# One woven weight stream for merge, output projection, MLP and the next layer's input projection

**Profiler page.** One profiled execution on the slowest core, in us unless ns is written; L12 is line 12 of the kernel. 1 busy time (PEld: TensorE's weight loads), 2 busy tenths in 40 slices (PEclk: granted clock), 3 DMA queues, 4 the chain that ended last, 5 costly groups with the idle time before them and its releaser, 6 DMA issues. The chain is left out here.

```text
span 5052.3 us, 52994 instructions
## 1 busy us (share of the span) xinstructions
PE 4256.2 (84%) x20559; PEld 3571.4 (71%) x20559; DVE 2675.7 (53%) x4260; ACT 1603.2 (32%) x2636; POOL 617.1 (12%) x397
## 2 busy tenths in 40 slices
PE   7995794579899898999879878598998977767998
PEld 5883693468888898999858635477876863446886
DVE  3223674549888766777632256644333225655343
ACT  2221222323556653332222115233222211613322
POOL 0000001000455753434100000000000000000000
PEclk9997896789999999999989978799999988878999
DMA  3442004333578789999634310132323421022232
GB/s 110 146 140 82 1 1 130 109 109 118 190 264 290 264 311 323 338 326 321 230 99 145 105 60 1 37 132 75 100 83 113 147 80 60 1 75 94 92 98 78
DMA packets 333853, 691.49 MB, mean 137 GB/s; under 512 B 24067, under 2 KB 89091, under 8 KB 332332
## 3 DMA queue, kind: packets, MB, share of 16 engines
q1 hardware_dynamic: 256380, 466.98, 28.4%
q0 software_dynamic: 36864, 134.23, 7.8%
q10 hardware_dynamic: 40368, 87.04, 4.5%
HBM read 583.04 MB, written 105.14 MB: 136 GB/s over the span
## 5 line engine op out<-in xcount | busy, mean ns | idle before, releaser
L310 DVE TENSOR_TENSOR in_w_low<-in_w,in_w_high 128x512 fp32r<-128x512 f32 x344 | 214.5, 686 | 650.8 <-ACT in_w_high L304 650.8
L354 PE MATMUL ps<-xn_high,in_w_high 128*128 128x512 f32 x1056 | 414.7, 393 | 51.0 <-DVE in_w_low L310 51.0
L1699 PE MATMUL ps<-xn_p_high,pe_w_high 128*128 128x384 f32 (+1 forms) x1152 | 413.9, 359 | 47.8 <-DVE pe_w_low L1889 47.4
L354 PE MATMUL ps<-xn_high,in_w_low 128*128 128x512 f32 x1056 | 414.0, 392 | 0.0
L354 PE MATMUL ps<-xn_low,in_w_high 128*128 128x512 f32 x1056 | 413.5, 392 | 0.0
L1699 PE MATMUL ps<-xn_p_high,pe_w_low 128*128 128x384 f32 (+1 forms) x1152 | 403.1, 350 | 0.0
L1699 PE MATMUL ps<-xn_p_low,pe_w_high 128*128 128x384 f32 (+1 forms) x1152 | 402.2, 349 | 0.0
L1889 DVE TENSOR_TENSOR pe_w_low<-pe_w_raw,pe_w_high 128x2048 fp32r<-128x2048 f32 x136 | 333.0, 2449 | 118.9 <-ACT pe_w_high L1806 118.5
L1806 ACT CAST pe_w_high<-pe_w_raw 128x2048 fp32r<-128x2048 f32 x136 | 259.1, 1907 | 363.5 <-DMA pe_w_raw<-in_peer_v 216.3
L1729 PE MATMUL ps<-pe_far_hidden_high,pe_w_high 128*128 128x384 f32 x1024 | 347.9, 340 | 26.2 <-DVE pe_near_hl L2015 26.1
L304 ACT CAST in_w_high<-in_w 128x512 fp32r<-128x512 f32 x344 | 187.5, 617 | 567.8 <-DMA in_w<-in_w_in 564.7
(11 more groups left out here) (534 smaller groups left out, 9371.7 us busy)
## 6 DMA issues: line engine op xcount, KB each, us to landing
in_w<-in_w_in SPq DMA_DIRECT2D x86, 1024.0 KB, 6.1
pe_w_raw<-in_peer_uT SPq DMA_DIRECT2D x64, 1024.0 KB, 7.4
pe_w_raw<-in_peer_v SPq DMA_DIRECT2D x64, 1024.0 KB, 7.3
dram_pf<-in_out ACTq DMA_DIRECT2D x33, 1024.0 KB, 8.3
mlp_w<-in_w_up SPq DMA_DIRECT2D x32, 1024.0 KB, 5.4
mlp_w<-in_w_down SPq DMA_DIRECT2D x32, 1024.0 KB, 5.0
dram_peer_hidden<-pe_rings_r ACTq DMA_DIRECT2D x64, 384.0 KB, 5.2
dram_peer_gates<-pe_near_gate_out SPq DMA_DIRECT2D x6, 4096.0 KB, 18.3
```

The lines of the kernel that those rows point to most:

```text
L310: dve.tensor_tensor(lo[:, s, c, :], raw[:, s, c, :], hi[:, s, c, :].bitcast(F32), ALU.subtract).then_inc(lo_done, 1)
L354: last = pe.matmul(k.ps[:, 4 * parity + q, :], a, b, start=(i == 0 and c == 0 and p == 0), stop=(i == upg - 1 and c == UC - 1 and p == 2))
L1699: last = pe.matmul(ps[:, q, 0:n], w[:, s, at], xp[:, 4 * i + c, 0:n], start=(i == 0 and c == 0 and p == 0), stop=(i == 1 and c == 3 and p ...
```

**Timings so far.**

| quantity | before |
|---|---|
| time, median of 3 runs | 5045.87 us (5044.41 to 5066.97) |
| profiled execution, its own time | 5054.12 us |
| profiled execution, span | 5052.3 us |
| TensorE (PE) busy | 4256.2 us, 84% |
| VectorE (DVE) busy | 2675.7 us, 53% |
| ScalarE (ACT) busy | 1603.2 us, 32% |
| GpSimd (POOL) busy | 617.1 us, 12% |
| mean granted TensorE clock | 0.912 of full speed |

**Computes.**

```python
for l in range(DEPTH_2):
    h = rmsnorm_2(x, norm_mix_g[l])
    proj = h @ w_in[l]
    (c_q, c_kv, k_pe, sb_q, sb_k, sb_v, r_q, r_k, r_v, r_g, gate_logits) = jnp.split(proj, splits, axis=-1)
    ...
    branches = jnp.stack([y_a, y_b, y_c], axis=2)
    up = jnp.einsum('bsnw,nwd->bsnd', branches, w_branch[l])
    gates = jax.nn.sigmoid(gate_logits.reshape(B, S, N_BRANCH, D_MODEL))
    x = x + jnp.einsum('bsnd,bsnd->bsd', gates, up) @ w_out[l]

    h = rmsnorm_2(x, norm_mlp_g[l])
    x = x + jnp.square(jax.nn.relu(h @ w_up[l])) @ w_down[l]
```

**Change tried.**

- Merge, output projection, MLP and (in the first layer) the input projection of the second layer become one function, `layer_tail`, in one block. All their weight units go through one stream of three slots; a unit is split by one instruction of 2048 elements per partition on ScalarE and one on VectorE (the first unit in four pieces), and the low part is written over the raw weights.
- Each engine's program is several tracks, merged into one fixed order by the planned times that the tracks yield (`weave` sorts by them; the instructions still wait on semaphores).
- The norms inside the stream multiply the matmul's input by the gain alone; squares are made on ScalarE and added on GpSimd, TensorE sums the columns once, and the reciprocal root is multiplied in when results leave PSUM: behind the ReLU in the MLP, at the eviction in the input projection.
- The latent projection and the rope key become groups of the stream.
- The first three weight units load during the last block of retention.
- The two layers are written out instead of looped, and tiles lie at fixed addresses.

```diff
-def turn_and_split(k, name, tile, hi, lo):
+def turn_and_split(k, name, tile, hi, lo, early=()):
     turned, hi_done, lo_done = k.sem(name + "_y_turned"), k.sem(name + "_y_hi"), k.sem(name + "_y_lo")
     with k.nc.Block() as block:
+        if early:
+            load_early(k, name, block, early)
...
+class Flow:
+    def __init__(self, k, name, raw, lo, hi, loads, start):
+        self.raw, self.lo, self.hi, self.loads, self.start = raw, lo, hi, loads, start
+        self.landed = [k.sem(f"{name}_w_landed{s}") for s in range(SLOTS)]
+        self.w_hi, self.w_lo, self.used = k.sem(name + "_w_hi"), k.sem(name + "_w_lo"), k.sem(name + "_w_used")
+    def load(self, sp, early):
+        for u in range(early, len(self.loads)):
+            yield self.start(u - 2)
+            if u >= SLOTS:
+                sp.wait_ge(self.used, u - SLOTS + 1)
+            sp.dma_start(self.tile(self.raw, u), self.loads[u]).then_inc(self.landed[u % SLOTS], 16)
...
+    def split_high(self, act, early):
+        for u in range(len(self.loads)):
+            yield self.start(u - 1) - 1.5 if u else -1.0
+            if u >= early:
+                act.wait_ge(self.landed[u % SLOTS], 16 * ((u - early_fill(u, early)) // SLOTS + 1))
+            for hi, raw in zip(self.pieces(self.hi, u), self.pieces(self.raw, u)):
+                act.copy(hi, raw).then_inc(self.w_hi, 1)
+    def split_low(self, dve):
+        for u in range(len(self.loads)):
+            yield self.start(u - 1) + 1.5 if u else 0.0
+            made = self.pieces_before(u)
+            for lo, raw, hi in zip(self.pieces(self.lo, u), self.pieces(self.raw, u), self.pieces(self.hi, u)):
+                made += 1
+                dve.wait_ge(self.w_hi, made)
+                dve.tensor_tensor(lo, raw, hi.bitcast(F32), ALU.subtract).then_inc(self.w_lo, 1)
...
+    def high(self, act):
+        for c in range(NC_D):
+            yield self.at(c) + 1.2
+            if c == 0:
+                if self.outer:
+                    act.wait_ge(self.gain_mixed, 1)
+                else:
+                    act.wait_ge(self.gain_in, 16)
+            act.wait_ge(*self.ready(c))
+            act.activation(self.xh[:, c, :], self.k.resid[:, c, :], ACT.Copy, scale=self.gain[:, c:c + 1]).then_inc(self.x_hi, 1)
...
+    def sums(self, pool):
+        for c in range(NC_D):
+            for o in range(self.rounds):
+                n = c * self.rounds + o
+                yield self.at(c) + 4.0 + (8.0 if self.outer else 0.0)
+                pool.wait_ge(self.squared, n + 1)
+                acc, sq = self.acc[o], self.sq[n % len(self.sq)]
+                if c == 0:
+                    pool.tensor_copy(acc, sq).then_inc(self.pooled, 1)
+                else:
+                    pool.wait_ge(self.pooled, n - self.rounds + 1)
+                    pool.tensor_tensor(acc, acc, sq, ALU.add).then_inc(self.pooled, 1)
...
+    def low(self, dve):
+        for c in range(NC_D):
+            yield self.at(c) + 2.2
+            dve.wait_ge(self.x_hi, c + 1)
+            dve.scalar_tensor_tensor(self.xl[:, c, :], self.k.resid[:, c, :], self.gain[:, c:c + 1], self.xh[:, c, :].bitcast(F32),
+                                     ALU.mult, ALU.subtract).then_inc(self.x_lo, 1)
...
+    def column_sums(self, pe, banks, free, at, turned):
+        yield at
+        pe.wait_ge(self.pooled, NC_D * self.rounds)
+        free(pe)
+        for o in range(self.rounds):
+            last = pe.matmul(banks[o], self.k.ones[:, :], self.acc[o], start=True, stop=True)
...
+    def evict_dve(self, dve):
+        ps = self.k.ps
+        for g, (kind, _, _) in enumerate(self.groups):
+            if self.evicted_by_act(g):
+                continue
+            for q in range(self.outs(g)):
+                yield self.when(g, q)
+                if g == 0 and q == 0:
+                    dve.wait_ge(self.norm.done, 12 if self.norm.outer else 2)
+                s, fill = self.slot(g)
+                if q == 0 and self.stores(g) and fill:
+                    dve.wait_ge(self.stored[s], 16 * fill)
+                self.done(dve, g, q)
+                bank = ps[:, self.sets[g % 2] + q, :]
+                if kind == FEATURE:
+                    dve.tensor_tensor(self.out[:, s, q, :], bank, self.norm.rstd, ALU.mult).then_inc(self.drained_v, 1)
...
+def layer_tail(k, name, at, branches, w_branch, w_o, w_up, w_down, gates, gain_dram, raw, early, entry=None):
+    nc, ps = k.nc, k.ps
+    sem = lambda n: k.sem(name + "_" + n)
+    nb, HB = len(branches), NC_D
+    B = FF // D
+    MERGE, OUT, UP, DOWN = "merge", "out", "up", "down"
+    units = [(MERGE, u // nb, u % nb) for u in range(2 * nb)]
+    units += [(OUT, 0, 0), (OUT, 1, 0), (OUT, 0, 1), (OUT, 1, 1)]
+    order = [(UP, 0), (UP, 1)]
+    for b in range(1, B):
+        order += [(UP, 2 * b), (DOWN, 2 * (b - 1)), (UP, 2 * b + 1), (DOWN, 2 * (b - 1) + 1)]
+    order += [(DOWN, 2 * B - 2), (DOWN, 2 * B - 1)]
+    units += [(kind, j, i) for kind, j in order for i in range(2)]
+    u_mlp, u_end = 2 * nb + 4, len(units)
+    def weights(kind, j, i):
+        if kind == MERGE:
+            return w_branch(i, j)
+        if kind == OUT:
+            return w_o(j, i)
+        return w_up(j, i) if kind == UP else w_down(j // 2, j % 2, i)
+    loads = [weights(*u) for u in units]
...
+            def dense():
+                for u, (kind, j, i) in enumerate(units):
+                    w_hi, w_lo = flow.tile(flow.hi, u), flow.tile(flow.lo, u)
+                    opens, closes = kind == MERGE or i == 0, kind == MERGE or i == 1
+                    for q in range(OUTS):
+                        yield start(u) + 10.9 * q / 4
+                        if q == 0:
+                            if u:
+                                flow.wait(pe, u, 0)
+                            if kind == OUT:
+                                pe.wait_ge(m_low, 4 * i + 4)
+                            elif kind == UP and j == 0:
+                                pe.wait_ge(norm.x_lo, 4 * i + 4)
+                            elif kind == DOWN:
+                                pe.wait_ge(h_lo, HB * (j // 2) + 4 * i + 4)
+                        if opens:
+                            free(u, q)
+                        bank = ps[:, 4 * bank_set(kind, j, u) + q, :]
+                        a, b = operand(kind, j, i)
+                        for c in range(4):
+                            if u == 0 and q == 0:
+                                flow.wait(pe, 0, c)
+                            for p, (w, x) in enumerate(((w_hi, a), (w_lo, a), (w_hi, b))):
+                                last = pe.matmul(bank, w[:, c, q * P:(q + 1) * P], x[:, c, :], start=(opens and c == 0 and p == 0),
+                                                 stop=(closes and c == 3 and p == 2))
+                        if q == OUTS - 1:
+                            last.then_inc(flow.used, 1)
+                        elif closes:
+                            last.then_inc(products, 1)
...
+            tracks = [dense(), norm.column_sums(pe, var_banks, lambda e: e.wait_ge(added, 2 * OUTS), t_norm, False)]
+            if ent is not None:
+                tracks += [ent.multiply(pe, lambda e, g, q: e.wait_ge(added, n_added - NC_D + OUTS * g + q + 1),
+                                        lambda e: (e.wait_ge(norm2.var, 1), e.wait_ge(norm2.row, 1))),
+                           norm2.column_sums(pe, var_banks, lambda e: e.wait_ge(added, n_added), t_norm2, True)]
+            weave(*tracks)
...
+            def hidden():
+                for n, u in enumerate(groups):
+                    kind, j = order[n]
+                    if kind != UP:
+                        continue
+                    for q in range(OUTS):
+                        c = OUTS * j + q
+                        yield max(start(u) + 10.9 * (q + 1) / 4 + 1.5, t_norm + 9.0)
+                        if c == 0:
+                            dve.wait_ge(norm.done, 1)
+                        dve.wait_ge(raised, c + 1)
+                        dve.tensor_tensor(r[:, q, :], r[:, q, :], rstd[:, :], ALU.mult).then_inc(scaled, 1)
+                        dve.wait_ge(scaled, 2 * c + 1)
+                        dve.tensor_tensor(r[:, q, :], r[:, q, :], r[:, q, :], ALU.mult).then_inc(scaled, 1)
...
+            tracks = [flow.split_low(dve), merges(), merged_low(), additions(), norm.low(dve), norm.roots_dve(dve, var_banks, t_norm + 1.0),
+                      hidden(), hidden_low()]
+            if ent is not None:
+                tracks += [norm2.low(dve), norm2.roots_dve(dve, var_banks, t_norm2 + 1.0, token), ent.evict_dve(dve)]
+            weave(*tracks)
...
-            with nc.Fori(0, 2) as l, ExitStack() as s2:
...
+            for l in range(2):
+                n_ = lambda name, l=l: f"{name}{l}"
+                pair_at = lambda name, kb: (at(n_(name) + "_high", kb, [P, 4, T], F32R), at(n_(name) + "_low", kb + 8, [P, 4, T], F32R))
```

(260 more changed lines are left out.)

265 lines of the change are left out of this document (240 added, 25 removed).

**Predicted.** TensorE sets the time, streaming inside stages and waiting between them. Removing the breaks saves 107 + 44 = 151 us; less 15 us for new work, 5046 - 136 = 4910 us, between 4885 and 4955.

**After the run.** Change in run time: -2.6%.

The time fell from 5055.82 us (median, 5044.41 to 5066.97) to 4918.3 us (4913.82 to 4931.09): a ratio of 0.9743, with a 95% interval of 0.9721 to 0.9765, or 137.5 us less. The profiled execution took 4914.32 us, with a span of 4912.5 us.

What follows compares the result with a forecast made beforehand.

Steps and rivals of the forecast that it cites:

- The price of streaming: Merge to input projection: 10.88 us per weight unit of 48 matmuls; 71 units (772 us) in the first layer, 42 (457 us) in the second.
- The allowance: Changed stretches: 7 us per layer to fill and drain, plus 15 us for GpSimd norm sums, early loads and late splits.
- The saving of 136 us: Both changed stretches: 107 us less in the first layer, 44 us in the second, 151 us in sum, less the 15 us estimate.
- The way to the other side: Fixed track orders delay splits: 1.6 us on each of 113 units loses 181 us, giving 5076 us; slower had chance 0.03.

**Why the prediction was right.**

**The main cause.** The kernel became faster because TensorE no longer stands still where an output projection, an MLP or the next input projection begins. Before, from the last product of one stage to the first of the next, 9.0, 28.0 and 33.8 us passed at these borders in the first layer, and 8.9 and 28.0 us in the second: 107.7 us. After, no pause above 1 us is left between the first and the last product of a stream. The changed stretches (from the transposes that end retention to the next norm outside the stream, one in each layer) gained 133.4 us in all.

What stood exposed was not the same at all borders. The forecast said that loads, splits and norms of a stage begin only when the stage before has ended. At the output projections the loads did. At the MLPs and the input projection the first two weight units were already loaded while the norm ran, so that the norm's own chain made the pause. The kernel before, at the first layer's MLP:

```profile
3400.99 1.76 SPq L154 DMA_DIRECT2D mlp_w<-in_w_up  x2
3401.05 8.83 PE L173 MATMUL ps<-tmp,ones_sb 128*128 128x512 f32 x16 [2.17 <-ACT tmp L161]
...
3415.47 1.28 ACT L167 CAST xn_high<-tmp 128x512 fp32r<-128x512 f32 x2 [4.21 <-DVE tmp L186]
...
3423.83 0.62 ACT L167 CAST xn_high<-tmp 128x512 fp32r<-128x512 f32 x1 [0.65 <-DVE tmp L186]
3425.47 4.26 ACT L304 CAST mlp_w_high<-mlp_w 128x512 fp32r<-128x512 f32 x8 [1.02 <-PEq L149]
...
3426.87 0.79 PE L354 MATMUL ps<-xn_high,mlp_w_high 128*128 128x512 f32 x1 [16.99 <-DVE mlp_w_low L310]
```

The weights landed within 7.5 us of their issue. TensorE's sums over the eight chunks took 8.8 us; then came the root and its reciprocal, until 3414.7 us, and the scaling and splitting of the eight chunks (their casts are L167), until 3425.2 us; only then were the landed weights split.

Waits of both kinds, put back into the changed kernel, show what they cost there. With the first weights of the five stages loaded only after the stage before, the stretches took 60.8 us more (12.2 us for each border); with the products behind the three norms waiting for the norm's root, 47.6 us more (15.9 us for each norm); with both, 82.8 us more, less than the sum, as the two chains partly run at the same time. At the norms these are not the waits of the kernel before, whose loads were hidden there. So the runs show that stops at these borders cost this much; how the gain is shared between loading and norms is read from the two traces.

**The rest of the gain**, some 51 us, was not undone by a run and is read from the traces. With weights and root both awaited in the changed kernel, TensorE lost 18.9, 17.0 and 18.9 us at the three norms, where the kernel before lost 28.0, 33.8 and 28.0 us: 35.0 us less. Two things are shorter at the first of them: the column sum (2.1 instead of 8.8 us, as GpSimd has added the squares), and the stretch from there to the first product (13.3 instead of 17.0 us), in which the eight chunks are no longer scaled and split. The latent projection and the rope key took 60.2 us from the last matmul of the input projection to the next norm; in the stream their three units' worth of matmuls take 3 x 10.88 = 32.6 us, and the stream's drain 6 us: 21.6 us less. Against this, the streams start 2.6 and 3.0 us later than the merges did. That makes 51.0 us.

**The price of streaming held.** The forecast counted 71 and 42 weight units at 10.88 us each, the pace inside the old MLP. In the first layer the stream ran from 3268.27 to 4045.98 us, 777.7 us, where the units make 772.5; the 5 us over are the first unit at the low clock (2.1 us) and the norms' column sums. In the second layer it ran from 4421.07 to 4881.7 us, 460.6 us for 457.0. A stream twice as long as the old MLP's did not lower the granted clock: it was 1.00 from 3377 to 4042 us.

**The allowance was right in size, not in its parts.** The forecast took 7 us for filling and draining in each layer, and 15 us more for squares summed on GpSimd, early loads and late splits: 29 us. Beyond the units at 10.88 us, the stretches from the end of retention on (790.9 and 469.3 us) took 18.4 and 12.3 us: 7.3 and 7.2 us before the first product, 5.2 and 3.6 us inside the streams, 5.9 and 1.5 us behind the last one. So filling and draining took 22 us where 14 were set, and the rest 9 where 15 were set; that the sum fits is partly luck. No wait for a late split is found inside the streams. The larger part of the first layer's drain, which the forecast did not name, is a store: the last group now ends in one of 1 MB, and the next norm waits until it has landed, 4.2 us after its issue. The issue and the next norm's first matmul on the timeline of the changed kernel:

```profile
4046.72 0.37 SPq L2934 DMA_DIRECT2D dram_pt<-tail_staged  x1
4051.92 0.34 SPq L152 DMA_DIRECT2D nq_gain<-in_mla_q_norm_g  x1
4051.94 1.67 ACT L161 ACTIVATE sq<-c_T 128x512 f32<-128x512 f32 x3 [5.24 <-PEq L89]
4052.62 3.78 PE L173 MATMUL ps<-sq,ones_sb 128*128 128x512 f32 x4 [6.65 <-ACT sq L161]
```

TensorE idles 6.65 us there. Before, the latent projection and the rope key came last and had no store; the pause ahead of that norm was 2.2 us. The start is 2.6 and 3.0 us longer, because the block that ends retention also waits until three megabytes have landed, though the first products need only the first: in the first layer its last split ended at 3260.4 us, and the loads moved data until about 3265.3 us.

The saving of 136 us in the forecast met 137.5 us by the medians, but that close a fit is partly chance: 133 us lie in the changed stretches, and the median of the kernel before came out 10 us above the 5046 us that the forecast started from.

**The way to the other side did not open.** The forecast named fixed instruction orders that could delay every split, at 1.6 us for each of 113 units. The streams have no pause above 1 us, and with the splits cut into four pieces, 33.8 us more work on VectorE, the stretches stayed within 0.6 us. The order has slack.

**The clock has a small part.** After a wait of 9.2 us TensorE starts again at the lower of its two clocks (1.2 instead of 2.4 GHz): the granted clock was 0.50 from 3268.27 to 3272.28 us and 1.00 from 3272.64 us on. The first ten matmuls of the stream go at about 0.43 us, the later ones at 0.227 us, on the timeline of the changed kernel's first unit:

```profile
3268.27 0.80 PE L3103 MATMUL ps<-ya_high,tail_w_high 128*128 128x512 f32 x1 [9.21 <-DVE tail_w_low L2634]
3268.87 0.63 PE L3103 MATMUL ps<-ya_high,tail_w_low 128*128 128x512 f32 x1
...
3271.85 0.63 PE L3103 MATMUL ps<-ya_low,tail_w_high 128*128 128x512 f32 x1
3272.28 0.52 PE L3103 MATMUL ps<-ya_high,tail_w_high 128*128 128x512 f32 x1
3272.64 0.40 PE L3103 MATMUL ps<-ya_high,tail_w_low 128*128 128x512 f32 x1
3272.87 0.39 PE L3103 MATMUL ps<-ya_low,tail_w_high 128*128 128x512 f32 x1
```

The unit takes 12.99 us instead of 10.88, so a restart costs 2.1 us on top of the wait ahead of it. For the five borders that are gone this is an estimated 10 us of the 133.4 us; inside the stages the clock was at 0.99 before and is at 1.00 now, so it followed the waits and was no cause of its own. The Trainium skill, in "TensorE: Matmul & The Clock Gate", Part 1, puts matmuls of 512 columns at 426.7 ns from start to start at the low clock and 215.7 ns at the high one. The trace agrees with the first (425 ns) and not quite with the second (227 ns).

**What to carry to other kernels.**

Where a profile shows one engine streaming at its pace inside stages and standing between them, price the streaming by its pitch and everything else as removable; that sum was within 17 us of the two stretches here. Then see which chain is exposed at each border, since the event that ends a wait need not be what made it long (here a weight split ended waits that a norm had made). To remove it, loads, splits and norms have to cross the stage border, and a norm's per-token factor can be applied behind the product, so that the product does not wait for it. Two chains that run side by side at one border cost less together than the sum of each alone (82.8 against 108.4 us), so removing only one of them leaves much of the wait; and what comes last in the new order (here a store) decides the drain.

**What the runs showed of the hardware.**

GpSimd's additions of the squares took longer beside VectorE's instructions with two inputs in SBUF (the on-chip memory), and one of those took longer too. On the timeline of the changed kernel, a split on VectorE, two additions on GpSimd, and the small instruction behind the split:

```profile
3369.11 2.29 DVE L2634 TENSOR_TENSOR tail_w_low<-tail_w_raw,tail_w_high 128x2048 fp32r<-128x2048 f32 x1
...
3369.63 4.61 POOL L2719 TENSOR_TENSOR tail_acc<-tail_acc,tail_r 128x512 f32<-128x512 f32 x2 [3.19 <-ACT tail_r L2705]
...
3371.31 1.78 DVE L2725 SCALAR_TENSOR_TENSOR tail_x_low<-home_resid,tail_gain,tail_x_high 128x512 fp32r<-128x512 f32 x1
```

Alone such an addition took 1.33 us and the small VectorE instruction 0.75 us; here two additions took 4.61 us and the instruction 1.78 us. The Trainium skill says of this, in "SBUF — State Buffer", section "SBUF: two separate sides", that the port pair that VectorE and GpSimd share is taken for a whole instruction and that the other engine blocks meanwhile. The trace agrees in kind: the split, which began first, kept its 2.29 us, and the instructions that came up beside it or beside the additions grew. No wait of TensorE shows it in the changed kernel, where the root is not awaited; with the root awaited, the wait for GpSimd was 6.3 us when splits streamed beside it, and 3.4 us when the splits came later.
